# The chunk states of a group made ahead of its outputs, the attention bias on VectorE, and a new order of the parts

**Profile.** One profiled execution on the slowest core, in us unless ns is written; L12 is line 12 of the kernel. 1 busy time (PEld: TensorE's weight loads), 2 busy tenths in 40 slices (PEclk: granted clock), 3 DMA queues, 4 the chain that ended last, 5 costly groups with the idle time before them and its releaser, 6 DMA issues.

```text
span 2127.1 us, 34180 instructions; the slowest of 8 cores (2082.4 to 2127.1 us)
## 1 busy us (share of the span) xinstructions
PE 1866.8 (88%) x10024; PEld 837.7 (39%) x10024; DVE 1405.5 (66%) x2384; ACT 1221.5 (57%) x2158; POOL 266.3 (13%) x434
## 2 busy tenths in 40 slices
...
GB/s 174 130 154 98 127 163 207 165 170 203 71 146 112 151 149 210 229 232 177 238 162 127 107 228 228 230 203 157 147 88 118 21 174 157 91 129 104 145 152 145
DMA packets 111060, 330.58 MB, mean 155 GB/s; under 512 B 14752, under 2 KB 33312, under 8 KB 110880
## 3 DMA queue, kind: packets, MB, share of 16 engines
...
## 4 chain that ended last, share of the span: by engine, by line
PE 61%; DMA 17%; DVE 8%; issue 7%; ACT 5%; SPq 1%; POOL 0%; DVEq 0%; ACTq 0%; POOLq 0%
PE ps_ps L705 35%; PE ps_ps L902 11%; DMA sb_ring_fw<-w 5%; DMA w<-sb_ring_fw 5%; PE ps_ps L858 4%; DMA sb_Er<-er_scr 3%; PE ps_ps L1035 2%; DVE sb_macc L1523 2%; DMA sb_facc<-pos 1%; DMA as_scr<-sb_Btok 1%; PE ps_ps L809 1%; PE ps_ps L700 1%; PE ps_ps L1010 1%; PE ps_ps L992 1%; PE ps_ps L816 1%
## 5 line engine op out<-in xcount | busy, mean ns | idle before, releaser
L705 PE MATMUL ps_ps<-sb_hF,sb_ring_fw 128*128 128x512 bf16 x2464 | 564.3, 384 | 20.9 <-DMA sb_ring_fw<-w 14.7
L705 PE MATMUL ps_ps<-sb_hM,sb_ring_mw 128*128 128x512 bf16 x1536 | 375.5, 391 | 28.2 <-DVE sb_macc L1518 11.8
L705 PEld LDWEIGHTS ps_ps<-sb_hF,sb_ring_fw 128*128 128x128 bf16 x2464 | 240.0, 99 | 312.1 <-issue 46.7
L902 PE MATMUL ps_ps<-sb_ring_fw,sb_uF 128*128 128x512 bf16 x1408 | 326.6, 385 | 11.0 <-DVE sb_xR L1672 5.8
L1646 DVE SCALAR_TENSOR_TENSOR sb_facc<-ps_ps,sb_cst,sb_facc 128x511 f32<-128x511 f32 x352 | 262.6, 746 | 20.7 <-DVE sb_facc L1641 0.5
L1285 ACT ACTIVATE sb_facc<-ps_ps,sb_cst 128x512 f32<-128x512 f32 x176 | 136.3, 776 | 226.9 <-PE ps_ps L705 226.4
L1523 DVE SCALAR_TENSOR_TENSOR sb_macc<-ps_ps,sb_cst,sb_macc 128x511 f32<-128x511 f32 x336 | 250.1, 744 | 15.0 <-DVE sb_macc L1518 0.5
L705 PEld LDWEIGHTS ps_ps<-sb_hM,sb_ring_mw 128*128 128x128 bf16 x1536 | 147.7, 100 | 207.6 <-issue 63.7
L902 PEld LDWEIGHTS ps_ps<-sb_ring_fw,sb_uF 128*128 128x128 bf16 x1408 | 135.8, 99 | 172.8 <-issue 28.8
L1661 DVE TENSOR_TENSOR sb_uF<-sb_uF,ps_ps 128x512 bf16<-128x512 bf16 x176 | 119.6, 682 | 95.3 <-PE ps_ps L705 87.8
L1850 POOL DMA_DIRECT2D sb_ring_fw<-w x152 | 83.2, 547 | 594.9 <-PE ps_ps L705 257.0
...
## 6 DMA issues: line engine op xcount, KB each, us to landing
...
```

The costliest lines, as they stand in the source:

```text
L705: last = e.matmul(ps[:, bk, :], w[:, kc, :], src[:, kc, :], start=(kc == 0), stop=(kc == 7))
L902: mm = e.matmul(ps[:, bk, :], uF[:, k, t * 128:(t + 1) * 128], w[:, m % 4, :], start=(k == 0), stop=(k == NFC - 1))
```

**Starting point.**

| | before |
|---|---|
| median of three runs | 2136.01 us (2127.84 to 2136.32) |
| profiled execution | 2128.87 us, span of its slowest core 2127.1 us |
| TensorE matmul busy | 1866.8 us (88%) |
| VectorE busy | 1405.5 us (66%) |
| ScalarE busy | 1221.5 us (57%) |
| GpSimd busy | 266.3 us (13%) |
| mean granted TensorE clock, slowest core | 0.941 |
| chain that ended last | TensorE 61%, DMA 17%, VectorE 8%, issue 7%, ScalarE 5% |

**Reference program.**

```python
def ssd_chunked(x, dt, A, Bm, Cm):          # 32 heads of 64, 8 groups of 4 heads, state 128
    ...
    y_diag = jnp.einsum("bclsge,bcsgep->bclgep", w, xd)
    states = jnp.einsum("bclgn,bclge,bclgep->bcgepn", Bc, decay_to_end, xd)
    chunk_decay = jnp.exp(a_cum[:, :, -1])

    def step(state, inp):
        dec, new = inp
        return state * dec[..., None, None] + new, state

    _, prev = lax.scan(step, init, (jnp.moveaxis(chunk_decay, 1, 0), jnp.moveaxis(states, 1, 0)))
    y_off = jnp.einsum("bclgn,bcgepn->bclgep", Cc, prev) * jnp.exp(a_cum)[..., None]
    y = (y_diag + y_off).reshape(b, c * L, h, p)

def reference(...):
    ...
        if layer < N_A_LAYERS:
            x = x + mamba2_mixer(rms_norm(x, a_norm[i]), ...)
        else:
            k_shared, v_shared = ...        # one K/V projection of the stream, keys normed, rotary
            q = rotary(rms_norm(q, q_norm[i]), positions)
            att = sliding_window_sink_attention(q, k_shared, v_shared, sinks[i])
            x = x + att @ w_o[i] + b_o[i]
        x = x + conv_ffn(x, f_norm[layer], ...)
```

**Patch.** The four state products of a group become one step (`states`), two to a bank. The state chain puts its first three bf16 copies into a new buffer `mid` instead of overwriting `prevB`, so the 32 output products of a group, which need the states entering each chunk, become one step behind the third copy. Outputs of the two halves go to two banks (`y_bank`) which the states used just before; before, both halves used one bank, and the states another. The bias moves from GpSimd to VectorE. The order strings of all engines are replaced. COPY_PASS becomes a table with the same value, 1, for both weight rings.

```diff
     "PE": """
-iiiiiiiiisisiisississiisississsissisiissisisissssisisssisississsiissiissississssiissiissississsiissisissisisssssiisissis
...
+iiiiiiiiissiiiisssissiisiiisssssiisssiiiiissssssiissiiissssissiissiiiissssssiisisiiiissssssiissiiissssissiissoossssssoss
...
-COPY_PASS = 1
-
-COPIED_AT = {TILE[key[1:]]: (r, j) for r in "fm" for j, key in enumerate(PLANS[r]) if key[0] == COPY_PASS}
+COPY_PASS = {"m": 1, "f": 1}
+
+COPIED_AT = {TILE[key[1:]]: (r, j) for r in "fm" for j, key in enumerate(PLANS[r]) if key[0] == COPY_PASS[r]}
...
+    mid = sb("mid", [128, 3, 256], BF16)
...
-    y_mm = event("y_mm", product(RB, R8, R4))
+    y_mm = event("y_mm", product(RB, R8, R2))
...
+    def y_bank(b, h):
+        return solo(b, 6 + h, 2 + h)
...
-        def ssd_out(b, g, t):
-            Wt, Cs, xtok, xE, Btok = (buf(b, g, n) for n in ("Wt", "Cs", "xtok", "xE", "Btok"))
-            yb = solo(b, 7, 3)
-            if t % 2 == 0:
-                pe.bank(yb, y_v.of(b, g, t // 2, 1))
-            pe.wait_ge(*wc_v.of(b, g, t // 2))
-            pe.wait_ge(*x_a.of(b, g))
-            if t > 0:
-                pe.wait_ge(*pb_a.of(b, g, t - 1))
-            elif b > 0:
-                pe.wait_ge(*pb_a.of(b - 1, g, 3))
-            else:
-                pe.wait_ge(*zero_v.of(4))
-            for j in R2:
-                cs = slice(j * 256 + (t % 2) * 128, j * 256 + (t % 2) * 128 + 128)
-                for k in R2:
-                    for hp in R2:
-                        i = 2 * j + hp
-                        lhs, rhs = ((xtok[:, t, i * 64:(i + 1) * 64], Wt),
-                                    (prevB[:, g * 256 + i * 64:g * 256 + (i + 1) * 64], Cs))[k]
-                        last = e.matmul(ps[hp * 64:(hp + 1) * 64, yb, cs], lhs, rhs[:, t, i * 128:(i + 1) * 128],
-                                        start=(k == 0), stop=(k == 1))
-            last.then_inc(*y_mm.by(b, g, t))
-            bk = solo(b, 6, 2)
+        def states(b, g):
+
+            xE, Btok = buf(b, g, "xE"), buf(b, g, "Btok")
             pe.wait_ge(*xe_v.of(b, g))
             pe.wait_ge(*b_a.of(b, g))
-            pe.bank(bk, pf_v.of(b, g, t))
-            e.matmul(ps[:, bk, 0:256], Btok[:, t, :], xE[:, t, :]).then_inc(*st_mm.by(b, g, t))
-            yield "y", b, g, t
+            for t in R4:
+                bk = y_bank(b, t // 2)
+                if t % 2 == 0:
+                    pe.bank(bk, pf_v.of(b, g, t + 1))
+                e.matmul(ps[:, bk, t % 2 * 256:t % 2 * 256 + 256], Btok[:, t, :], xE[:, t, :]).then_inc(*st_mm.by(b, g, t))
+            yield "st", b, g
+
+        def ssd_out(b, g):
+            Wt, Cs, xtok = (buf(b, g, n) for n in ("Wt", "Cs", "xtok"))
+            pe.wait_ge(*wc_v.of(b, g, 1))
+            pe.wait_ge(*cs_v.of(b, g, 1))
+            pe.wait_ge(*x_a.of(b, g))
+            pe.wait_ge(*pb_a.of(b, g, 2))
+            pe.wait_ge(*(pb_a.of(b - 1, g, 3) if b > 0 else zero_v.of(4)))
+            for t in R4:
+                yb = y_bank(b, t // 2)
+                if t % 2 == 0:
+                    pe.bank(yb, y_v.of(b, g, t // 2, 1))
+                prev = prevB[:, g * 256:(g + 1) * 256] if t == 0 else mid[:, t - 1, :]
+                for j in R2:
+                    cs = slice(j * 256 + (t % 2) * 128, j * 256 + (t % 2) * 128 + 128)
+                    for k in R2:
+                        for hp in R2:
+                            i = 2 * j + hp
+                            lhs, rhs = ((xtok[:, t, i * 64:(i + 1) * 64], Wt), (prev[:, i * 64:(i + 1) * 64], Cs))[k]
+                            last = e.matmul(ps[hp * 64:(hp + 1) * 64, yb, cs], lhs, rhs[:, t, i * 128:(i + 1) * 128],
+                                            start=(k == 0), stop=(k == 1))
+                if t % 2 == 1:
+                    last.then_inc(*y_mm.by(b, g, t // 2))
+            yield "y", b, g
...
-                    for t in R4:
-                        yield from ssd_out(b, g, t)
+                    yield from states(b, g)
+                    yield from ssd_out(b, g)
...
                 for t in R4:
                     act.wait_ge(*pf_v.of(b, g, t))
-                    act.wait_ge(*y_mm.of(b, g, t))
-                    e.activation(prevB[:, gs], prevF[:, gs], AF.Copy).then_inc(*pb_a.by(b, g, t))
+                    if t < 3:
+                        if (b, g) != (0, 0):
+                            act.wait_ge(*y_mm.of(*GROUPS[GROUPS.index((b, g)) - 1], 1))
+                        dst = mid[:, t, :]
+                    else:
+                        act.wait_ge(*y_mm.of(b, g, 1))
+                        dst = prevB[:, gs]
+                    e.activation(dst, prevF[:, gs], AF.Copy).then_inc(*pb_a.by(b, g, t))
                     yield "prevB", b, g, t
...
-                    dve.wait_ge(*st_mm.of(b, g, t))
+                    dve.wait_ge(*st_mm.of(b, g, t | 1))
                     if t > 0:
                         dve.wait_ge(*pb_a.of(b, g, t - 1))
                     elif b > 0:
                         dve.wait_ge(*pb_a.of(b - 1, g, 3))
-                    e.tensor_tensor(prevF[:, gs], buf(b, g, "stmp"), ps[:, solo(b, 6, 2), 0:256], OP.add).then_inc(*pf_v.by(b, g, t))
+                    e.tensor_tensor(prevF[:, gs], buf(b, g, "stmp"), ps[:, y_bank(b, t // 2), t % 2 * 256:t % 2 * 256 + 256], OP.add).then_inc(*pf_v.by(b, g, t))
                     yield "prevF", b, g, t
...
-                yb = solo(b, 7, 3)
                 for h in R2:
                     ts = slice(h * 256, h * 256 + 256)
-                    dve.wait_ge(*y_mm.of(b, g, 2 * h + 1))
+                    yb = y_bank(b, h)
+                    dve.wait_ge(*y_mm.of(b, g, h))
...
+        def att_bias():
+            for b in RB:
+                bob = f32v(att(b)["hkv"][:, 8:12, :]).rearrange("p a n -> p (a n)")
+                for t in R4:
+                    v = xr[b % 2][:, t, :]
+                    dve.wait_ge(*bo_in.of(b))
+                    dve.wait_ge(*an_a.of(b, t, 3))
+                    e.tensor_tensor(v, v, bob, OP.add).then_inc(*bo_p.by(b, t))
+                    yield "bo", b, t
...
-        def att_bias():
-            for b in RB:
-                bob = f32v(att(b)["hkv"][:, 8:12, :]).rearrange("p a n -> p (a n)")
-                for t in R4:
-                    v = xr[b % 2][:, t, :]
-                    pool.wait_ge(*bo_in.of(b))
-                    pool.wait_ge(*an_a.of(b, t, 3))
-                    e.tensor_tensor(v, v, bob, OP.add).then_inc(*bo_p.by(b, t))
-                    yield "bo", b, t
-
-        weave(ORDER["POOL"], m=casts("m"), f=casts("f"), s=state(), h=halo_in(), l=halo_ffn(), a=att_bias())
+        weave(ORDER["POOL"], m=casts("m"), f=casts("f"), s=state(), h=halo_in(), l=halo_ffn())
```

More of the change, by code:

```diff
@@ L205 @@
[L205 to L213, removed]
-    "ACT": """
-hhhhhhhhhhhhhhhcchhchhhhzczszzzzcscsszcssczzbbzzbzcssbcsssggcczzbgzbzzczbgsssggcsscbcgzbzgbzbzzzcssgcgbscscszzbzgbgzbzcz
@@ L216 @@
[L216 to L225, removed]
@@ L226 @@
-lqllfqqulflfqqfllfuffpfppddfpufpfddpupddppddppddppddppddpddxxxxxxxxxxxxxxxxffffuffffuffffuffffuffffuffu""",
-    "DVE": """
[L228 to L246, removed]
@@ L247 @@
-dffffffffffffuuffffuffffuffffuufffffufffuffffuufffffufffuffffuufffffufffuffffuufffffufuuudddddddd""",
+iiiiiiiiissiiiisssissiisiiisssssiisssiiiiissssssiissiiissssissiissiiiissssssiisisiiiissssssiissiiissssissiissoossssssoss
+sosooooiiooooooiiooffiiffifffsiffisffififfsisisfffiisffisfsfifsfiisffsisffsiisffsiffsfiisfsfsisffsifsissifffiisfsfsissff
+iisffsfsifiissfsissfisfsfsiiffffisssisisfisfsfsffiifsffsisisfisfisfssiifsfssfsffsnnsnssnaaaasaaaaaaasiaaaoaaaaoaaaaaoaoa
+aaiaiaaaaaaioaaaoaaoaoaaaiaiaaaiaxaaaxaiaaaxaixaaaxaxxiaaixsxsxxisisxisffsifsffsiifsffiisfsfsisffsifsffsifffsfffffffffff
@@ new lines @@
+fffffffffffifffffffffffffffffffsfsffsfffffsisfsffisififsffffffififffsfsfsfffsffsifsfsifffifisffififssfsisfffffsifsfsifff
+ififisssissfisffsiifsfiisfsiisfsfsffsfisfsfffifffiisfsfsfsfsffsfsfsfnfnnnsaaaaisaaaaaoaaaaaoaaaaoaaaaoaaaiiaaiaaaaoaaoao
+aoaiaaaiaiaaaaisxaaaxaiaaaiaixaaaxiiaaaaiaiaaaxaxxssaaiixxxsisxisxsisffffiffffsfffsfsisfffffsfffffiffsfffisiffffsiffifsf
+sisfsisffffisfsisfffissfisfisifsffisifsfsiffisffisfsisffffsiisfsffsififfffffisfisfsfffiisffffffsffffffffffffffffffffffff
+ffsisisfffifsfsifsfsfffsfffsfsffsfffffsfsfsffsfsffsfsfsfffnnsnnaaaaaaaaasaaaoaaaoaaaaaoaaaaoaaaaaaaoaaoaoaoafafaaaaaaaaa
@@ new lines @@
+aaxaaaaxaaaaxaaaxaaaaxaaafxfxxffffffffffffffffffffffffffffffffffffffffffffffffffffffffffffffffffffnnnfnffaafaaaffaafaaaf
+aafafffaaafafffaaaffafffaaaffafaaaafffafafafffffafaffaffaaffaaffafffffffaaafafaaafafaaaffaafaaffafaaafafffaaaffafxxaaxxx
+xxfxxxfxffxfffffffffffffffffffffffffffffffffffffffffffffffffffffffffffffffffffff""",
+    "ACT": """
+hhhhhhhhhhhhhhhcchhhhhhzcczszzzzcczssscsscbzbzzzbcczsssbsgcgscgzzbzzzzbcbgccsssssbggcgzbgbzzzzbcczssbscssggcgzzzbzzzbcbg
+ccsssbsszggczgzzzbczgbccbcssssszggzbzzzzbcbgbgccssscssbzggzzzzbzbgbgsssbsggsgbbbghhbhhgggghhhhhhhhhhhhfffffffffffffffhfh
@@ new lines @@
```

(41 more changed lines are left out.)

14 lines of the change are left out of this document (6 added, 8 removed).

**Outcome.** The kernel now needs 5.5% less time.

The kernel after the change takes 2013.16 us, the median of four runs (2010.76 to 2053.97), against 2131.93 us (2121.52 to 2136.32) for the kernel before beside it: a ratio of 0.9446 [0.9397, 0.9495], 119 us less. The profiled execution took 2010.76 us, its slowest core 2009.2 us at a mean granted TensorE clock of 0.966 (before 0.941). In some executions (2053.97 us above is one) the cores of one die show a lower clock and take longer; ratios and their intervals leave these out, and the run of the new order with the old steps, which has only two others, is given by those two without an interval.

The account below looks back on a forecast made before the run. TensorE, its matmuls busy for 88% of the span, was taken to set the end. The terms summed as 2136 - 17 - 15 - 20 + 8 = 2092 us; 2096 us was taken, range 2045 to 2145 us.

Parts of the forecast that it names:

- The output products: TensorE's queue: 1024 products in 32 steps instead of 128; half of a 34 us excess goes, 17 us saved.
- The state products: TensorE's queue: they ran alone, 290 ns each against 115 ns dense; rows of four save 15 of 22 us.
- The wait for the copied state: TensorE's 37.3 us in 16 waits: three copies before one wait, other parts' steps filling the gap, 20 us saved.
- The bias on VectorE: Bias leaves GpSimd's queue; 16 steps cost about 22 us on VectorE, of which 8 us reach TensorE as loss.
- The new order, "zero on average": The new order may give or cost more than any other term; taken as zero on average, wide range.
- The way to the other side: Later blocks: shared banks hold up 24 groups at about 2 us, time about 2150 us; chance of slower 0.15.

**Why the forecast had the direction and missed the size.**

**Main cause of the measured outcome.** The new steps and the new order belong together, and neither is worth by itself what the pair is. In the kernel after, going back to one step per chunk costs about 73 us (about 2090 against 2018 us; the two were timed on different chips, and their ratios to the kernel before give 67 to 78 us). In the order of before, with the bias on GpSimd and the letters moved as little as the new steps allow, the new steps made the kernel 48 us slower (2190 against 2142 us, 1.0225 [1.0182, 1.0267]). The order and the bias with the old steps gave 2090 us, 51 us less than before, about 20 of them the bias. So of the 119 us gained, roughly 73 are the new steps in an order made for them, 31 the order (51 - 20, by subtraction: it was not run alone) and 20 the bias; the three add up to 124 us because they come from different comparisons. The forecast had 52, 0 and -8 us for them. Its terms add up to 2092 us, and 2096 us was taken.

**The output products.** The forecast took 17 us off for 1024 small products in 32 steps instead of 128. Measured on the same rows, 896 of them: 81.0 to 63.4 us, 17.6 us less. The amount was right, but partly by luck, for its reason was misread: half of an excess of 33 ns per product over the 57 ns of a dense row was to go (90 against 57 ns). The two rows that were added overlap in time. With overlap counted once, the 1024 products took 55.0 us before, 54 ns each, so there was no such excess; they take 37.5 us now, 37 ns each.

**The state products.** The forecast took 15 us off because they would no longer run alone; measured 32.5 to 17.7 us, 14.8 us. As a row that was right. But part of a state product's time had run beside the last outputs: output and state products together fell by 26.2 us (83.8 to 57.6 us), not by 32, and TensorE's whole busy time at full clock by 19.1 us.

**The wait for the copied state.** The forecast took 20 us off the 37.3 us that TensorE waits for it; measured 31.9 us gone (37.3 to 5.4 us). The reason given, that other steps stand between a group's states and its outputs, holds only with an order that puts them in the right places. With the same steps in the old order that wait was 41.3 us.

Together the forecast had 52 us for the steps. In the new order, the traces with one step per chunk and with the new steps are 77.4 us apart: 25.0 us of TensorE's work at full clock, 10.0 us of busy time lost to the low clock and 42.3 us of idle time, most of it the wait for the copied state (38.0 to 5.4 us).

**The bias on VectorE.** This step failed in sign. It was taken as 8 us lost, 22 us of new work on a busier engine of which 8 would reach TensorE. Measured, moving it alone made the kernel before 20 us faster (0.9904 [0.9875, 0.9933]), and putting it back on GpSimd made the kernel after 14 to 24 us slower. The sums take 1.22 us each on VectorE, 14.4 + 4.9 = 19.3 us for 16, and 2.3 to 2.9 us on GpSimd. But VectorE's total busy time fell all the same, by 7 us over the whole change and by as much with the bias alone moved (1405.5 to 1399.0 us): while GpSimd ran the sums, VectorE's own small instructions on data in SBUF took 2.0 to 2.9 us in place of 0.15 to 0.75 us, and TensorE waited 5.8 us for one result behind them. In the kernel before the trace showed it already: two of four scans of VectorE ran beside GpSimd's sums and took 2.38 and 2.50 us, and the four together 5.44 us, where the kernel after does them in 1.37 us. Summed over all VectorE instructions that met one of the sums, the kernel before spent about 24 us above their usual (median) times. The forecast read only GpSimd's own row (30.8 us, off the path) and not what it did to the rows of its neighbour. That is 28 us between +8 and -20.

The Trainium skill, page "SBUF — State Buffer", section "Who interferes with whom", says that VectorE and GpSimd share a pair of SBUF ports as an exclusive lock, that a VectorE instruction with two SBUF inputs contends with a GpSimd instruction that reads SBUF, and that the loser fully blocks. By that rule a small VectorE sum would last as long as one of GpSimd's; the trace agrees: 2.29 us for a sum of 128 x 3 beside sums of 9.90 / 4 = 2.5 us, and the instruction with one input in PSUM kept its 0.73 us.

**The new order, "zero on average".** This is the step that failed most. The forecast put the order at nothing because it might give or cost more than any other term. The order was worth about 31 us with the old steps, by subtraction, and in the one adaptation of the old order that was run the new steps cost 48 us. Rows show part of what it did: gaps of TensorE over 2 us fell from 137.8 to 79.1 us with the old steps, and VectorE stood 25.8 us instead of 54.3 us at the head of its queue for two kinds of loads (positions, and decays written to memory and read back; 39.2 us in the kernel after). The single longest of those stands, 18.0 us, was not the reason by itself: with the steps that stood for it moved later and nothing else, the kernel before took 2143.67 us (0.9996 [0.9967, 1.0024]). Which of the many moves in the new order carries the 31 us stays open.

**The way to the other side.** It was named as two banks that hold up each group of the later blocks, 24 groups at about 2 us, for 2150 us. With the new steps in the old order TensorE idled about 62 us between states and outputs in those 24 groups, 2.6 us each on the mean, and the kernel took 2190 us. But the shared banks are not shown as the cause: the eight groups of the first block, whose products spread over five banks, idled about 30 us, more for each, and in the later blocks 13 groups had next to nothing and three had 41 us. That the mean is near the 2 us named is luck. In the new order it is 18 us, 0.7 us each, with the same banks. So the condition lies in the order, to which the forecast gave no price.

**What was not in the sum.** The clock had no term. The span fell by 117.9 us, of which 34.3 us were busy time no longer lost to 1.2 GHz (79.5 to 45.2 us). The mean granted clock of the slowest core went from 0.941 to 0.966. Idle time fell with it, 260.2 to 195.8 us, but the two do not always go together: with the bias back on GpSimd idle time rose by 21.7 us and the loss stayed at 45.2 us.
